# Modulation rows turned by one small product each and read back from memory, with the start of the kernel reordered

### What is the reference?

```python
def rmsnorm(x, g):
    r = x32 * lax.rsqrt(jnp.mean(x32 * x32, axis=-1, keepdims=True) + EPS)
    return (r * g.astype(jnp.float32)).astype(x.dtype)

def hybrid_layer(x, c, ...):
    mod = (jax.nn.silu(c) @ w_ada + b_ada).reshape(B, N_MOD, D)[:, :, None, :]
    shift_m, scale_m, gate_m, shift_f, scale_f, gate_f = [mod[:, j] for j in range(N_MOD)]
    h = rmsnorm(x, g_mix) * (1.0 + scale_m) + shift_m
    proj = h @ w_in                       # 1024 -> 3072: q, k, v, g_ret, x_lru, g_lru
    ...                                   # rotary on q and k, retention; causal conv and RG-LRU
    mix = jnp.concatenate([ret_out, lru_out], axis=-1) @ w_out
    x = x + gate_m * mix
    h = rmsnorm(x, g_ffn) * (1.0 + scale_f) + shift_f
    u = h @ w_up_conv
    gv = h @ w_up_gate
    uc, s_conv_ffn_new = causal_dwconv(u, s_conv_ffn, conv_ffn_w, conv_ffn_b)
    f = (jax.nn.gelu(uc) * gv) @ w_down
    x = x + gate_f * f                    # then one last rmsnorm
# x_prompt (8, 2048, 1024), x_sample (128, 1, 1024), d_ff 2816, all float32
```

### Which lines change?

Four of the six prompt rows (`gate_m`, the two rows of the FFN's norm, and `gate_f`) are no longer made by `pe_row`. One product with the column block as weights and the identity as data gives 8 x 128 values in a bank that is in use anyway; DVE copies them to `mrow`, and SyncE stores them as 8 pieces of 512 bytes in `row_scr` and reads the 4 KB back to all 128 partitions. `sh_row` and `gs_row` of the mixer's norm stay as they were.

At the start, the table of tile 1 has a buffer of its own (`tab1`, in the place where `gate_m` comes later) and is loaded early; `xsT` is loaded first; the loads of `w_ada` wait for two x tiles, not four; in slot 0 the order of the products, of the squares on ACT and of the scales on DVE is another; and the samples' sum of squares and norm move from slots 1 and 2 to the start. `ret_bank` names the banks as they were.

```diff
@@ allocate
     at(gm, "gate_f", [128, D])
+    at(gm, "tab1", [128, 2, 8, 64])
+ROW_SEM = ["d_gm", "d_fsh", "d_fgs", "d_gf"]
+ROW_WITH_ADA = {6: 0, 8: 1, 10: 2}
+def mrow(B):
+    return B["s_sq"][0:8].rearrange("p a b -> p (a b)")
+def row_source(B, r):
+    return B["gsf"][:] if r == 2 else B["modT"][:, (2, 3, 4, 5)[r], :, 16]
@@ sp_program
     sp_load_x(e, G, B, S, 4)
+    e.dma_start(out=B["tab1"][:], in_=G["c_rope"][cols(1)]).then_inc(S["d_tab1"], 16)
@@ sp_slot
-    if tau + 1 < NT:
-        e.wait_ge(S["rot"], tau + 1)
+    if 1 <= tau < NT - 1:
+        e.wait_ge(S["rot"], tau + 1 if tau >= 2 else 1)
         e.dma_start(out=B["tab"][:], in_=G["c_rope"][cols(tau + 1)]).then_inc(S["d_tab"], 16)
+    if tau == 4:
+        sp_store_row(e, G, B, S, 0)
+        e.wait_ge(S["rot"], 2)
+        sp_load_row(e, G, S, 0, B["gate_m"])
+    if tau == 7:
+        sp_store_row(e, G, B, S, 1)
+    if tau == 9:
+        sp_store_row(e, G, B, S, 2)
+    if tau == 11:
+        e.wait_ge(S["hs"], NT)
+        sp_load_row(e, G, S, 2, B["gs_row"])
+        e.wait_ge(S["hh"], NT - 4)
+        sp_load_row(e, G, S, 1, B["sh_row"])
+        sp_store_row(e, G, B, S, 3)
@@ sp_tail
+    for bank in out_banks(NT - 1):
+        e.wait_ge(S["free" + bank], F.up(bank, "O", NT - 1))
+    sp_load_row(e, G, S, 3, B["gate_f"])
+def sp_store_row(e, G, B, S, r):
+    e.wait_ge(S["mrow"], r + 1)
+    e.dma_start(out=G["row_scr"][r].rearrange("(k p) -> k p", p=128), in_=mrow(B)).then_inc(S[ROW_SEM[r]], 16)
+def sp_load_row(e, G, S, r, dst):
+    e.wait_ge(S[ROW_SEM[r]], 16)
+    e.dma_start(out=dst[:], in_=G["row_scr"][r].partition_broadcast(128)).then_inc(S[ROW_SEM[r]], 16)
@@ pe_ada
+    if hb in ROW_WITH_ADA:
+        i = pe_mrow(e, B, S, F, bank, ROW_WITH_ADA[hb])
+def pe_mrow(e, B, S, F, bank, r):
+    ...
+    return e.matmul(B["ps" + bank][0:8, cols(1)], row_source(B, r), B["ident"][:], start=True, stop=True)
@@ pe_slot
     if T == 0:
+        pe_L1_half(e, B, S, F, 0, 0)
+        pe_x(e, B, S, F, 4)
         pe_qk(e, B, S, F, 1)
+        pe_L1_half(e, B, S, F, 0, 1)
+        pe_qkT(e, B, S, F, 0)
         pe_L1(e, B, S, F, 1)
@@ pe_bg (in slots 1, 2, 3 and 11; pe_ffn_bg loses the rows of gate_f alike)
-        pe_sum(e, B, S, F, "3", "ss1", B["s_sq"])
-        pe_row(e, B, S, F, "3", ("gm", tau - 2), tau - 2, lambda k: B["modT"][:, 2, k, 16:17])
-            pe_row(e, B, S, F, "5", ("fsh", half), half, lambda k: B["modT"][:, 3, k, 16:17])
-            pe_row(e, B, S, F, "5", ("fgs", half), half, lambda k: B["gsf"][:, k:k + 1])
@@ act_slot
         act_L1(e, B, S, F, 1)
+        act_square(e, B, S, F, 5, B["h"][:])
...
-    if tau + 5 < NT + 4:
+    if 1 <= tau < NT - 1:
         act_square(e, B, S, F, tau + 5, B["h"][:])
@@ act_bg (and in slot 11 and act_ffn_bg alike)
-        act_row(e, B, S, F, "3", "gm", tau - 2, B["gate_m"])
@@ dve
+def dve_mrow(e, B, S, bank, r):
+    if r >= 1:
+        e.wait_ge(S[ROW_SEM[r - 1]], 16)
+    e.tensor_copy(mrow(B), B["ps" + bank][0:8, cols(1)]).then_inc(S["mrow"], 1)
@@ dve_slot
-    dve_scale(e, B, S, F, tau + 4)
     if T != 1:
+        dve_scale(e, B, S, F, tau + 4)
         dve_rope(e, B, S, F, T)
...
         dve_conv(e, B, S, F, 1, c)
+        dve_scale(e, B, S, F, 5)
@@ pool_program
-    for T in range(4):
+    for T in range(2):
         e.wait_ge(xsem(S, T), 16)
```

More of the change, by code:

```diff
@@ L98 @@
     + ["dve", "act", "pool"]
-    + ["d_ident", "d_vfm", "d_c", "d_xs", "d_mask", "d_rot", "d_sst", "d_tab", "d_xt", "d_xe0", "d_xe1", "d_xe2", "d_xe3",
+    + ["d_ident", "d_vfm", "d_c", "d_xs", "d_mask", "d_rot", "d_sst", "d_tab", "d_tab1", "d_gm", "d_fsh", "d_fgs", "d_gf", "mrow", "d_xt", "d_xe0", "d_xe1", "d_xe2", "d_xe3",
        "d_w0", "d_w1", "d_w2", "d_w3", "d_wri", "d_wout"] + ["d_win%d" % j for j in range(6)]
@@ L151, in declare @@
     d["x1_scr"] = nc.dram_tensor("x1_scr", [SEQ, D], F32, kind="Internal").ap()
+    d["row_scr"] = nc.dram_tensor("row_scr", [4, D], F32, kind="Internal").ap()
     return d
@@ L348, in out_banks, with ret_bank @@
     return LAST_BANKS[n % 3], LAST_BANKS[(n + 1) % 3]
+def ret_bank(T):
+    return "0" if T == NT - 1 else "6"
+ROW_SEM = ["d_gm", "d_fsh", "d_fgs", "d_gf"]
[4 more added lines that the diff above has]
+    return B["gsf"][:] if r == 2 else B["modT"][:, (2, 3, 4, 5)[r], :, 16]
 def sp_program(e, G, B, S, F):
@@ L357, in sp_program @@
     e.dma_start(out=B["ident"][:], in_=G["c_ident"]).then_inc(S["d_ident"], 16)
+    e.dma_start(out=B["xsT"][:], in_=G["xsT"]).then_inc(S["d_xs"], 16)
     for T in range(4):
@@ L362, in sp_program @@
     sp_load_x(e, G, B, S, 4)
+    e.dma_start(out=B["tab1"][:], in_=G["c_rope"][cols(1)]).then_inc(S["d_tab1"], 16)
     e.dma_start(out=B["maskT"][:], in_=G["c_maskT"]).then_inc(S["d_mask"], 16)
-    e.dma_start(out=B["xsT"][:], in_=G["xsT"]).then_inc(S["d_xs"], 16)
     e.dma_start(out=B["s_h0"][:], in_=G["st_hT"]).then_inc(S["d_sst"], 16)
@@ L518, in pe_program @@
             pe_row(e, B, S, F, "23"[hb], ("sh", hb), hb, lambda k: B["modT"][:, 0, k, 16:17])
+            if hb == 1:
+                e.wait_ge(S["cst"], 1)
+                e.wait_ge(S["s_sq"], 1)
+                pe_sum(e, B, S, F, "7", "ss1", B["s_sq"])
         else:
@@ L564, in pe_ada @@
             i = e.matmul(B["ps" + bank][:, c * 17:(c + 1) * 17], w[:, kc, cols(c)], B["scT"][:, kc, :], start=kc == 0, stop=kc == 7)
+    if hb in ROW_WITH_ADA:
+        i = pe_mrow(e, B, S, F, bank, ROW_WITH_ADA[hb])
     i.then_inc(S["full" + bank], 1)
+def pe_mrow(e, B, S, F, bank, r):
+    if r == 2:
+        e.wait_ge(S["gsf"], 1)
+    else:
+        last = (5, 7, 9, 11)[r]
+        e.wait_ge(S["free" + ada_bank(last)], ada_up(F, last))
+    return e.matmul(B["ps" + bank][0:8, cols(1)], row_source(B, r), B["ident"][:], start=True, stop=True)
 def pe_row(e, B, S, F, bank, key, half, col):
@@ L598, in pe_L1, with pe_L1_half @@
 def pe_L1(e, B, S, F, i):
+    for half in range(2):
+        pe_L1_half(e, B, S, F, i, half)
+def pe_L1_half(e, B, S, F, i, half):
     s, c = divmod(i, 4)
     hT = B["hT%d" % (s % 2)]
+    j, bank = ((4, "2"), (5, "3"))[half]
     e.wait_ge(S["free5"], F.up("5", "x", 4 * s + 3))
[L602 to L607, removed]
+    e.wait_ge(S["d_win%d" % j], 16)
+    pe_fill(e, S, F, bank, "L1", i)
+    for kc in range(8):
+        m = e.matmul(B["ps" + bank][:, :], B["win%d" % j][:, kc, cols(c)], hT[:, kc, :], start=kc == 0, stop=kc == 7)
+    m.then_inc(S["full" + bank], 1)
 def pe_L2(e, B, S, F, i):
@@ L627, in pe_slot @@
         pe_o_kv(e, B, S, F, tau - 1)
[L628 to L631, removed]
     if T == 0:
+        pe_L1_half(e, B, S, F, 0, 0)
+        pe_x(e, B, S, F, 4)
         pe_qk(e, B, S, F, 1)
+        pe_L1_half(e, B, S, F, 0, 1)
+        pe_qkT(e, B, S, F, 0)
         pe_L1(e, B, S, F, 1)
+    else:
+        if T != 1:
+            pe_L1(e, B, S, F, T)
+        pe_x(e, B, S, F, tau + 4)
+        pe_qkT(e, B, S, F, T)
     e.wait_ge(S["free01"], F.up("01", "qk", 1 if T == 0 else T))
@@ L642, in pe_slot @@
     if tau >= 2:
-        pe_retT(e, B, S, F, tau - 2, "6")
+        pe_retT(e, B, S, F, tau - 2, ret_bank(tau - 2))
     pe_bg(e, B, S, F, tau)
@@ L698, in pe_O @@
     s, t = divmod(T, 4)
-    retb = "0" if T == NT - 1 else "6"
+    retb = ret_bank(T)
     e.wait_ge(S["free" + retb], F.up(retb, "retT", T))
@@ L735, in pe_bg @@
         pe_ada(e, B, S, F, ADA_SLOT[tau])
-    if tau == 1:
-        e.wait_ge(S["cst"], 1)
-        e.wait_ge(S["s_sq"], 1)
-        pe_sum(e, B, S, F, "3", "ss1", B["s_sq"])
-    if tau in (2, 3):
-        e.wait_ge(S["free" + ada_bank(2 + tau)], ada_up(F, 2 + tau))
-        pe_row(e, B, S, F, "3", ("gm", tau - 2), tau - 2, lambda k: B["modT"][:, 2, k, 16:17])
     if 4 <= tau <= 7:
@@ L766, in pe_bg @@
         pe_fill(e, S, F, "5", "sqT")
+        pe_mrow(e, B, S, F, "5", 3)
         for h in range(4):
@@ L769, in pe_bg @@
         i.then_inc(S["full5"], 1)
-    if tau == 11:
-        for half in range(2):
-            e.wait_ge(S["free" + ada_bank(6 + half)], ada_up(F, 6 + half))
-            pe_row(e, B, S, F, "5", ("fsh", half), half, lambda k: B["modT"][:, 3, k, 16:17])
-        e.wait_ge(S["gsf"], 1)
-        for half in range(2):
-            pe_row(e, B, S, F, "5", ("fgs", half), half, lambda k: B["gsf"][:, k:k + 1])
 SKV_BANK = ["4", "5", "6", "4"]
@@ L893, in pe_ffn_bg @@
 def pe_ffn_bg(e, B, S, F, s, m):
[L894 to L897, removed]
     if (s, m) == (0, 8):
@@ L958, in act_program @@
         act_square(e, B, S, F, T, B["he%d" % T][:])
+    e.wait_ge(S["d_xs"], 16)
+    e.activation(B["s_sq"][:], B["xsT"][:], AF.Square).then_inc(S["s_sq"], 1)
     for bank, half in (("2", 0), ("3", 1)):
@@ L965, in act_program @@
         act_x(e, B, S, F, T)
-    e.wait_ge(S["d_xs"], 16)
-    e.activation(B["s_sq"][:], B["xsT"][:], AF.Square).then_inc(S["s_sq"], 1)
     for tau in range(NT):
@@ L1071, in act_slot @@
     e.activation(B["sg%d" % (T % 2)][:], B["ps1"][:, :], AF.Tanh, scale=0.5).then_inc(S["tg"], 1)
```

(42 more changed lines are left out.)

### What did one profiled run look like?

One profiled execution on the slowest core, in us unless ns is written; L12 is line 12 of the kernel. 1 busy time (PEld: TensorE's weight loads), 2 busy tenths in 40 slices (PEclk: granted clock), 3 DMA queues, 4 the chain that ended last, 5 costly groups with the idle time before them and its releaser, 6 DMA issues.

```text
span 962.9 us, 16208 instructions; the slowest of 8 cores (951.1 to 962.9 us)
## 1 busy us (share of the span) xinstructions
PE 854.6 (89%) x5244; PEld 426.5 (44%) x5244; DVE 566.9 (59%) x1001; ACT 428.2 (44%) x719; POOL 284.4 (30%) x400
## 2 busy tenths in 40 slices
PE   0457788999888889999999889999999999999996
PEld 0433454454444444444445554444444444444442
DVE  0063698878888687675464422576426763366643
ACT  3023779778586475572233312344324433243310
POOL 3121656545457454361114022011231103300000
PEclk9997899999899998888889889999999999999999
DMA  8999864474535365699999943310152002330002
GB/s 190 173 179 184 151 163 89 94 164 138 118 107 132 73 171 153 171 172 145 198 243 179 169 101 66 88 44 1 28 132 83 25 1 67 87 103 29 1 28 83
DMA packets 51906, 108.94 MB, mean 113 GB/s; under 512 B 10336, under 2 KB 20208, under 8 KB 50544
## 3 DMA queue, kind: packets, MB, share of 16 engines
q0 software_dynamic: 19920, 53.22, 34.6%
q1 hardware_dynamic: 31904, 54.68, 17.6%
HBM read 124.60 MB, written 21.82 MB: 152 GB/s over the span
## 4 chain that ended last, share of the span: by engine, by line
PE 72%; DVE 11%; DMA 7%; issue 6%; POOL 2%; ACT 1%; DVEq 0%; SPq 0%; POOLq 0%; ACTq 0%
PE ps L842 16%; PE ps L846 16%; PE ps L874 14%; PE ps L594 9%; PE ps L707 6%; DMA sb_wada<-w_ada 3%; PE ps L606 2%; PE ps L788 2%; DMA sb_tab<-c_rope 1%; DVE sb_m L1288 1%; DVE sb_rot L1292 1%; DMA sb_xe<-xp 1%; PE ps L586 1%; PE ps L929 1%; PE ps L572 1%
## 5 line engine op out<-in xcount | busy, mean ns | idle before, releaser
L842 PE MATMUL ps<-sb_hT,sb_wc 128*128 128x512 bf16 x704 | 172.3, 389 | 1.2 <-DVE sb_ac L1561 1.2
L846 PE MATMUL ps<-sb_hT,sb_wg 128*128 128x512 bf16 x704 | 172.1, 389 | 0.0
L1561 DVE SCALAR_TENSOR_TENSOR sb_ac<-ps,sb_vfm,sb_ac 128x511 f32<-128x511 f32 (+1 forms) x176 | 131.8, 749 | 56.0 <-ACT sb_ac L1137 39.4
L594 PE MATMUL ps<-sb_win,sb_hT 128*128 128x512 bf16 x512 | 129.6, 411 | 9.5 <-DVE sb_m L1290 5.2
L846 PEld LDWEIGHTS ps<-sb_hT,sb_wg 128*128 128x128 bf16 x704 | 69.8, 100 | 88.0 <-issue 20.2
L842 PEld LDWEIGHTS ps<-sb_hT,sb_wc 128*128 128x128 bf16 x704 | 69.9, 100 | 87.1 <-issue 19.8
L1136 ACT ACTIVATE sb_ucar<-ps 128x2 f32<-128x2 f32 x88 | 15.2, 172 | 200.0 <-PE ps L842 199.8
L874 PE MATMUL ps<-sb_wdn_hi,sb_aT 128*128 128x512 bf16 x448 | 103.0, 382 | 0.0
L1597 DVE TENSOR_TENSOR sb_yt<-ps,sb_gate_f 128x512 f32<-128x512 f32 x32 | 21.8, 690 | 109.8 <-PE ps L874 61.9
L1760 POOL TENSOR_TENSOR sb_h<-sb_xt,sb_sh_row 128x1024 bf16<-128x1024 f32 x28 | 68.7, 2454 | 58.6 <-DVE sb_xt L1258 43.3
L594 PEld LDWEIGHTS ps<-sb_win,sb_hT 128*128 128x128 bf16 x512 | 51.6, 104 | 77.7 <-issue 38.6
(11 more groups left out here) (252 smaller groups left out, 1302.5 us busy)
## 6 DMA issues: line engine op xcount, KB each, us to landing
sb_wada<-w_ada POOLq DMA_DIRECT2D x12, 1024.0 KB, 11.6
sb_tab<-c_rope SPq DMA_DIRECT2D x16, 512.0 KB, 7.3
sb_xt<-x_scr SPq DMA_DIRECT2D x16, 512.0 KB, 3.9
yp<-sb_yt SPq DMA_DIRECT2D x15, 512.0 KB, 4.8
sb_xt<-xp SPq DMA_DIRECT2D x12, 512.0 KB, 5.4
sb_win<-w_in POOLq DMA_DIRECT2D x6, 1024.0 KB, 48.2
sb_x1t<-xp POOLq DMA_DIRECT2D x12, 512.0 KB, 6.4
x_scr<-sb_x1t SPq DMA_DIRECT2D x12, 512.0 KB, 6.5
```

Of the source, the lines that this page charges most:

```text
L594: i = e.matmul(ps, hT[:, kc, cols(T % 4)], B["win%d" % j][:, kc, :], start=kc == 0, stop=kc == 7)
L842: i = e.matmul(B["ps" + bu][:, :], wc[:, c, kc, :], B["hT0"][:, kc, :], start=kc == 0, stop=kc == 7)
L846: i = e.matmul(B["ps" + bg][:, :], wg[:, c, kc, :], B["hT0"][:, kc, :], start=kc == 0, stop=kc == 7)
L1561: i = e.scalar_tensor_tensor(ac[:, sh:512], B["ps" + bu][:, 0:512 - sh], B["vfm"][:, o:o + 1], ac[:, sh:512], ALU.mult, ALU.add)
```

### How long did it take before?

| | us |
|---|---|
| median of 3 executions (lowest, highest) | 962.71 (961.15, 964.74) |
| the profiled execution | 964.82 |
| span of its slowest core, which the page shows | 962.9 |
| spans of the 8 cores | 951.1 to 962.9 |
| PE / DVE / ACT / POOL busy | 854.6 / 566.9 / 428.2 / 284.4 |

### Faster or slower?

The kernel now needs 1.0% less time.

| | before | after |
|---|---|---|
| median, 20 executions each | 962.95 us | 954.73 us |
| ratio after / before, 95% interval | | 0.9899 (0.9885 to 0.9913) |
| span of the slowest core in the profile | 962.9 us | 953.8 us |
| PE / DVE / ACT / POOL busy in it | 854.6 / 566.9 / 428.2 / 284.4 us | 829.2 / 563.4 / 423.6 / 283.4 us |

The kernel is 1.0% faster. The forecast was 950.2 us between 942 and 959, and "faster". The ratio compares fast executions alone, while the two medians also take in a few executions in a slower state at a lower clock; so the gain is 8 us by the medians and 10 by the ratio.

A forecast was written before the change was run, and what follows sets the result against it. It took the first 110 us to be bound by waits through transfers and DVE, the mixer's slots mostly by PE. Savings of 7.4 + 4.0 + 1.1 = 12.5 us off 962.7 gave 950.2 us, between 942 and 959.

The forecast's parts named there:

- The two waits at the start go: At the start, PE's idle 5.16 and 5.19 us go, 10.4 us; 3 us taken back for weights, 7.4 us remain.
- The earlier start of w_ada is worth nothing: In the first stage, loading w_ada earlier counts as nothing, since the transfers there are already nearly full.
- The samples' sum and norm: The samples' sum of squares leaves a filled stretch, 1.94 us, and their norm leaves DVE's chain; counted as 1.1 us.
- Four rows of 2.25 us are 7.9 us of PE net: In the mixer, four rows cost 9.0 us, replacement products 1.1 us; half of 7.9 us counted, 4.0 us.
- The row reads come a slot or more before their use: The row loads that replace PE's rows come a slot or more before use, so they are priced at nothing.
- The strongest way to no gain: Start bound by w_ada and w_in bytes, broadcast reads delaying SyncE's x loads; about 962 us; 0.13 within half a per cent.

### Why was the prediction right, and which step was off?

The main cause: the change takes 11 to 12 us off the mixer (the FFN's first product moves from 423.5 to 424.3 us before, to 412.2), some 4 us by the new start and 7 to 9 us by the rows, and a part of that is given back by one of its own transfers, the read of `gate_f` to all partitions among the up weights of the FFN. With that read left out (and `gate_m` in `gate_f`'s place) the kernel took 0.9856 of the time before (0.9833 to 0.9878), with it 0.9899 (0.9885 to 0.9913): the read costs about 4 us, and the two intervals lie apart. With only the start changed the kernel took 0.9937 (0.9917 to 0.9958), with only the four rows changed 0.9965 (0.9942 to 0.9988); the two multiply to 0.9902. The forecast was 12.5 us off; measured were 8 us between the medians and 10 by the ratio.

Where the read bears is the wait of PE for the up weights in the first FFN super-tile (medians of the 8 cores, us):

| kernel | read among the up weights | first FFN product | longest wait for up weights | first down product |
|---|---|---|---|---|
| before, two traces | no | 424.3, 423.5 | 8.4, 10.5 | 550.2, 551.2 |
| only the start changed | no | 419.7 | 11.5 | 548.3 |
| only the rows changed | yes | 419.0 | 18.4 | 551.4 |
| the whole change | yes | 412.2 | 18.8 | 543.8 |
| the change without the read | no | 411.7 | 12.1 | 537.8 |

At equal arrival of PE the wait is some 7 us longer with the read, twice; in the first of these pairs about 3 us of it are the row's products, which with only the start changed still stand ahead of the wait. With the read in both, an arrival 6.8 us earlier made the wait only 0.4 us longer. These are single traces; the two of the kernel before differ by 2 us.

1. *The two waits at the start go, 10.4 us, and 3 us come back for the weights: 7.4.* Right in mechanism and in size. Both waits (5.16 us for a rotary step whose table load took 13.78 us, and 5.19 us for h) are gone from the timeline, and waits for w_in grew from 2.4 to 5.7 us, by 3.3 (on the slowest core of each; the medians of the 8 cores went from 2.9 to 4.9). Tile 5 is transposed 7.5 us earlier. Some 3 us of that are lost by tile 8 (4.6 us ahead there). The chain shows an x tile there that takes 8.7 us to land; that this load is the cause was not tested.

2. *The earlier start of w_ada is worth nothing.* Right: the load that ends that stage starts 2.9 us earlier and takes 31.95 us, not 28.91.

3. *The samples' sum and norm, 1.1 us.* With point 1 this made 8.5 us for the start; the start alone measured 0.9937, 6 us (4 to 8 by the interval). The two together were sized somewhat too high; what the samples' part gave by itself was not measured.

4. *Four rows of 2.25 us are 7.9 us of PE net, and half of that comes back: 4.0 us.* The 3.4 us that the rows alone measured look like a hit, but that is luck: two errors cancel in it. First, the busy time was not the cost. In slot 11 the rows had a bank to themselves that PE filled and ACT emptied in turn, so 4.5 us of products took 6.9 us from the first row to the next work, all of it between two pieces of work on PE. From tile 15 to the FFN's first product the rows alone took 7 to 9 us off, and not 4.0. (The four small products are 1.6 us busy, and not 1.1, which changes little.) Second, the next step failed.

5. *The row reads come a slot or more before their use, so they cost nothing.* This is the step that failed. It asked when the row is needed, and not what the read stands in front of. The read of `gate_f`, 512 KB, was issued at 483 us, when the transfers were full and PE was about to wait for the up weights. It cost about 4 us by the ratios above, and 7 by the median end of one trace each (948.9 with it, 941.8 without). Up-weight pieces landed 14.3 us after issue with the read and 11.1 without it, and the x tile behind the read in SyncE's queue 20.7 and 14.8 (medians of the 8 cores). The Trainium skill, "DMA: Bandwidth & Descriptors", section "Queues, rings and completion order", says that every DMA engine serves the queues it has work for in turn, packet by packet. The trace agrees as far as it goes, since a read on SyncE's queue delayed weights on GpSimd's; the size of a turn is not shown by any run.

6. *The strongest way to no gain: the waits come back as waits for weights.* It named the right mechanism in the wrong place. At the start, w_in took back 3.3 of 10.4 us; the larger loss was at the FFN's first super-tile, which the forecast did not look at. The page before was of a core whose lower clock hid the wait there; the waits of six other cores, 8.0 to 10.3 us, could have been read in the trace before. They also show that the row of `gate_f` was the wrong one to replace, as an estimate: its products and copies took 3 us right ahead of a wait of 10 us, so that taking them off PE could gain nothing there, while the read that came for them cost 4. The change with the row of `gate_f` alone left to PE was not run.

Order alone did not give the loss back. With 1.8 MB of down weights moved behind the up weights, the wait for up weights fell from 18.8 to 8.5 us and the kernel kept its time (0.9895, 0.9879 to 0.9911), since PE then waited 5.7 and 2.9 us for down weights. With the gate's read moved behind the weights the wait fell by 4.0 us, and the time by less than its interval can tell (0.9882, 0.9865 to 0.9899): there the read stood in front of the next x tile, which landed 10.5 us after its issue instead of 5.6. Only leaving the 512 KB out helped. That the bytes of this stretch are its whole limit is not shown.

### What carries over to other kernels?

When work leaves a stage, look for what the next stage waits for, on every core and not on the slowest alone, before the saving is counted: here PE already waited 8 to 10 us for weights in the FFN, so work taken off PE just ahead of that wait gains nothing, and bytes put in front of those weights cost time. A transfer that replaces engine work is priced by what else is in the queues when it is issued, not by how early its data are ready; a read of 512 KB issued at 157 us showed no wait for it, and one issued at 483 us cost about 4 us. And work that two engines do in turn in one bank costs the sum of both (6.9 us for 4.5 us of products), so the busy time of one of them is too small a price.

### What did the runs show of the hardware that was not expected?

The wait also cost clock. The stretches of core 4 after, at the wait for the up weights (start:end, length; busy time and records of PE, PE's weight loads, DVE, ACT and POOL; granted clock, DMA share, GB/s):

```profile
470.00:490.00 20.00, 19.88 (x136) 10.15 (x133) 11.29 (x19) 6.89 (x16) 2.35 (x1) 1.00 1.05 240
490.00:510.00 20.00, 0.46 (x3) 0.00 (x0) 1.78 (x3) 0.10 (x1) 10.60 (x13) 0.61 1.04 188
510.00:514.00 4.00, 3.65 (x9) 1.31 (x10) 0.00 (x0) 0.00 (x0) 0.00 (x0) 0.50 1.09 173
```

After 19.9 us of idle time the granted clock is 0.50, the level of 1.2 GHz, and the first eight products take 3.57 us, where eight take 1.89 at full clock, 2.4 GHz: 1.7 us more that belong to the wait. The kernel before paid this too: after its wait of 10.07 us its first eight products took 3.57 us. The Trainium skill, "TensorE: Matmul & The Clock Gate", section "Part 1: The HAM clock gate", has the idle array at 1.2 GHz and the busy one at 2.4; the trace agrees.

The read of 512 KB cost more than its bytes: at the 198 GB/s that the changed kernel moved on average from 440 to 520 us, it is 2.6 us of transfer, as an estimate, and leaving it out gave 4 us by the ratios and 7 by the traces. What makes up the difference was not measured by itself.
